# RWKV block inverse: 64x64 diagonal blocks side by side, instead of 128x128 matrices

### Which function is being tuned?

```python
def step(state, inp):
    r_t, w_t, k_t, v_t, a_t, b_t = inp
    sa = jnp.einsum('bhij,bhj->bhi', state, a_t)
    state = (state * w_t[:, :, None, :] + sa[..., None] * b_t[:, :, None, :]
             + v_t[..., None] * k_t[:, :, None, :])
    return state, jnp.einsum('bhij,bhj->bhi', state, r_t)
```

### Which lines change?

Up to the last level, every head's matrix is kept as its two 64x64 diagonal blocks only: block 0 on partitions 0 to 63, block 1 on partitions 64 to 127. A product is then two matmuls of 64x64 for each head, one with operands on partitions 0 to 63 and output on PSUM partitions 0 to 63, one with both on 64 to 127. X and its transpose lie beside each other in w_XX; a level computes the update of both (the second as another product of P1 and X transposed), and VectorE adds both in one operation on 128x512. The transposes and their copies are gone. The mask products are made by VectorE for all heads in one operation of 128x512, into one of four buffers. The last level's P1 is written to PSUM partitions 64 to 127. The diff, without the table of the semaphores' counts:

```diff
@@ -136,7 +136,7 @@
 
 
 
-CONSTS = [("ident", 128), ("neghalf", 1), ("ucent", 256), ("mask4", 512), ("merge", 128 * 7), ("rest", 128),
+CONSTS = [("ident", 128), ("neghalf", 1), ("ucent", 256), ("mask4", 512), ("merge", 64 * 6), ("ident64", 64), ("rest", 128),
           ("ones", 128), ("headones", 128), ("swap", 128), ("cos", 256), ("sin", 256),
           ("decay", 1024), ("zeta", 8), ("xi", 8), ("headsel", 2), ("iota8", 8), ("slot", 128)]
 FIRST_CONSTS = 129
@@ -173,9 +173,11 @@
     c["mask4"] = np.concatenate([strict, incl, strict, incl], 1)
     c["ident"] = np.eye(P)
     merge = []
-    for b in (1, 2, 4, 8, 16, 32, 64):
-        merge.append((s // (2 * b) == t // (2 * b)) & (s % (2 * b) < b) & (t % (2 * b) >= b))
+    own_t = 64 * (s // 64) + np.arange(64)[None, :]
+    for b in (1, 2, 4, 8, 16, 32):
+        merge.append((s // (2 * b) == own_t // (2 * b)) & (s % (2 * b) < b) & (own_t % (2 * b) >= b))
     c["merge"] = np.concatenate(merge, 1)
+    c["ident64"] = (s == own_t)
     c["rest"] = (s > t)
     c["ones"] = np.ones((P, P))
     c["headones"] = (s // DH == t // DH)
@@ -405,10 +407,13 @@
         w_S = area(66, 512).rearrange("p (c n) -> p c n", c=CT)
         w_vd = area(69, 256)
         w_AT = area(16, 4096).rearrange("p (h q n) -> p h q n", h=8, q=4)
-        w_LT = area(32, 1024).rearrange("p (h n) -> p h n", h=8)
-        w_X = area(36, 1024).rearrange("p (h n) -> p h n", h=8)
-        w_XT = area(40, 1024).rearrange("p (h n) -> p h n", h=8)
-        w_P1 = area(44, 1024).rearrange("p (h n) -> p h n", h=8)
+        w_XT = area(32, 1024).rearrange("p (h n) -> p h n", h=8)
+
+
+        w_XX = area(36, 1024).rearrange("p (g x h n) -> p g x h n", g=2, x=2, h=4)
+        w_L = [area(kb, 512).rearrange("p (h n) -> p h n", h=8) for kb in (40, 42, 46, 54)]
+        w_P1 = area(44, 512).rearrange("p (h n) -> p h n", h=8)
+        w_LT = area(52, 512).rearrange("p (h n) -> p h n", h=8)
         w_kt = area(48, 512)
         w_bt = area(50, 512)
         w_w = area(52, 512)
@@ -911,6 +916,14 @@
                         m = tr(b[:, c * P:(c + 1) * P], src[:, c, 0:P], ident)
                     full(m, ("kbt", l, i))
 
+            def blocks(b, at, lhs, rhs):
+
+                for i in range(4):
+                    for p0 in (0, 64):
+                        ps = slice(p0, p0 + 64)
+                        m = mm(b[ps, at + i * 64:at + (i + 1) * 64], lhs(i, ps), rhs(i, ps), start=True, stop=True)
+                return m
+
             def core(l, tt):
 
                 for h in range(HEADS):
@@ -934,56 +947,45 @@
                 for g in range(2):
                     need(pe, "XTi", l, 2 * tt + g + 1)
                     b = open_bank(pe, "A", ("X0", l, tt, g), "Xi", l, 2 * tt + g + 1)
-                    for i in range(4):
-                        m = tr(b[:, i * P:(i + 1) * P], w_XT[:, 4 * g + i, :], ident)
-                    full(m, ("X0", l, tt, g))
+                    full(blocks(b, 0, lambda i, ps: w_XX[ps, g, 1, i, :], lambda i, ps: cst("ident64")[ps, :]),
+                         ("X0", l, tt, g))
                 if tt:
                     gate_rows(l, 1, 1, (1, 2, 3))
-                for v in range(LEVELS):
+                for v in range(LEVELS - 1):
                     for g in range(2):
 
-                        if v == 0:
-                            need(pe, "LT0", l, 2 * tt + g + 1)
-                        elif v < LEVELS - 1:
-                            need(pe, "LTm", l, 8 * tt + 2 * (v - 1) + g + 1)
+                        need(pe, "LTm", l, 6 * tt + (g + 1 if v == 0 else v + 2))
                         if v == 0:
                             need(pe, "Xi", l, 2 * tt + g + 1)
                         else:
-                            need(pe, "Xu", l, 10 * tt + 2 * (v - 1) + g + 1)
+                            need(pe, "Xu", l, 14 * tt + 2 * (v - 1) + g + 1)
                         b = open_bank(pe, "A", ("P1", l, tt, v, g), "P1", l, 12 * tt + 2 * v + g + 1)
-                        for i in range(4):
-                            if v < LEVELS - 1:
-                                m = mm(b[:, i * P:(i + 1) * P], w_LT[:, 4 * g + i, :], w_X[:, 4 * g + i, :],
-                                       start=True, stop=True)
-                            else:
-
-                                m = mm(b[0:64, i * 64:(i + 1) * 64], w_AT[0:64, 4 * g + i, 0, 64:P],
-                                       w_X[0:64, 4 * g + i, 0:64], start=True, stop=True)
-                        full(m, ("P1", l, tt, v, g))
-                        if v:
-
-                            b = open_bank(pe, "A", ("XTC", l, tt, v - 1, g), "XTc", l, 10 * tt + 2 * (v - 1) + g + 1)
-                            for i in range(4):
-                                m = tr(b[:, i * P:(i + 1) * P], w_X[:, 4 * g + i, :], ident)
-                            full(m, ("XTC", l, tt, v - 1, g))
+                        full(blocks(b, 0, lambda i, ps: w_L[v % 4][ps, 4 * g + i, :], lambda i, ps: w_XX[ps, g, 0, i, :]),
+                             ("P1", l, tt, v, g))
                     for g in range(2):
 
                         need(pe, "P1", l, 12 * tt + 2 * v + g + 1)
-                        if v > 0:
-                            need(pe, "XTc", l, 10 * tt + 2 * (v - 1) + g + 1)
-                        if v < LEVELS - 1:
-                            name, sig, k = ("XU", l, tt, v, g), "Xu", 10 * tt + 2 * v + g + 1
-                        else:
-                            name, sig, k = ("XTU", l, tt, g), "XTu", 2 * tt + g + 1
-                        b = open_bank(pe, "A", name, sig, l, k)
-                        for i in range(4):
-                            if v < LEVELS - 1:
-                                m = mm(b[:, i * P:(i + 1) * P], w_XT[:, 4 * g + i, :], w_P1[:, 4 * g + i, :],
-                                       start=True, stop=True)
-                            else:
-                                m = mm(b[0:64, i * 64:(i + 1) * 64], w_P1[64:P, 4 * g + i, 0:64],
-                                       w_XT[64:P, 4 * g + i, 64:P], start=True, stop=True)
-                        full(m, name)
+                        b = open_bank(pe, "A", ("XU", l, tt, v, g), "Xu", l,
+                                      14 * tt + (2 * v + g + 1 if v < 4 else 8 + 3 * g + 3))
+                        blocks(b, 0, lambda i, ps: w_XX[ps, g, 1, i, :], lambda i, ps: w_P1[ps, 4 * g + i, :])
+                        full(blocks(b, T, lambda i, ps: w_P1[ps, 4 * g + i, :], lambda i, ps: w_XX[ps, g, 1, i, :]),
+                             ("XU", l, tt, v, g))
+                for g in range(2):
+
+                    need(pe, "Xu", l, 14 * tt + 8 + 3 * g + 1)
+                    b = open_bank(pe, "A", ("P1", l, tt, LEVELS - 1, g), "P1", l, 12 * tt + 2 * (LEVELS - 1) + g + 1)
+                    for i in range(4):
+                        m = mm(b[64:P, i * 64:(i + 1) * 64], w_AT[0:64, 4 * g + i, 0, 64:P], w_XX[0:64, g, 0, i, :],
+                               start=True, stop=True)
+                    full(m, ("P1", l, tt, LEVELS - 1, g))
+                for g in range(2):
+                    need(pe, "P1", l, 12 * tt + 2 * (LEVELS - 1) + g + 1)
+                    need(pe, "Xu", l, 14 * tt + 8 + 3 * g + 3)
+                    b = open_bank(pe, "A", ("XTU", l, tt, g), "XTu", l, 2 * tt + g + 1)
+                    for i in range(4):
+                        m = mm(b[0:64, i * 64:(i + 1) * 64], w_P1[64:P, 4 * g + i, :], w_XT[64:P, 4 * g + i, 64:P],
+                               start=True, stop=True)
+                    full(m, ("XTU", l, tt, g))
                 need(pe, "vtok", l, 2)
 
                 def heads_product(name, sig, terms, state):
@@ -1618,18 +1620,12 @@
                 for tt in range(TT):
                     for g in range(2):
                         b = bank(act, ("X0", l, tt, g))
-                        up(copy(w_X[:, 4 * g:4 * g + 4, :], b[:, :].rearrange("p (h n) -> p h n", h=4)), "Xi")
+                        up(copy(w_XX[:, g, 0], b[:, 0:T].rearrange("p (h n) -> p h n", h=4)), "Xi")
                     for v in range(LEVELS):
                         for g in range(2):
                             b = bank(act, ("P1", l, tt, v, g))
-                            if v < LEVELS - 1:
-                                up(copy(w_P1[:, 4 * g:4 * g + 4, :], b[:, :].rearrange("p (h n) -> p h n", h=4)), "P1")
-                            else:
-                                up(copy(w_P1[64:P, 4 * g:4 * g + 4, 0:64],
-                                        b[0:64, 0:256].rearrange("p (h n) -> p h n", h=4)), "P1")
-                            if v:
-                                b = bank(act, ("XTC", l, tt, v - 1, g))
-                                up(copy(w_XT[:, 4 * g:4 * g + 4, :], b[:, :].rearrange("p (h n) -> p h n", h=4)), "XTc")
+                            ps = slice(0 if v < LEVELS - 1 else 64, P)
```

(39 more changed lines are left out.)

### Where does the old version spend its time?

One profiled execution on the slowest core, in us unless ns is written; L12 is line 12 of the kernel. 1 busy time (PEld: TensorE's weight loads), 2 busy tenths in 40 slices (PEclk: granted clock), 3 DMA queues, 4 the chain that ended last, 5 costly groups with the idle time before them and its releaser, 6 DMA issues.

```text
span 2080.6 us, 29590 instructions
## 1 busy us (share of the span) xinstructions
PE 1982.6 (95%) x10924; PEld 1705.2 (82%) x10924; DVE 1596.8 (77%) x1878; ACT 1256.3 (60%) x1488; POOL 80.3 (4%) x90
## 2 busy tenths in 40 slices
PE   7998999899989998999789999999999999999996
PEld 7997988699979886888678888788878878788785
DVE  6768456565548776466489999999989999899996
ACT  5445245344446453254268787787877777777784
POOL 0010220000000011110000000000000000000000
PEclk9999999999989999999789999999999999999999
DMA  7342016445343432117269999998999989899992
GB/s 274 118 162 88 35 41 244 161 163 202 124 169 122 142 122 81 41 41 274 81 238 368 325 377 347 330 380 322 371 341 340 380 321 372 310 374 351 341 384 104
DMA packets 212834, 486.90 MB, mean 234 GB/s; under 512 B 10528, under 2 KB 14752, under 8 KB 212544
## 3 DMA queue, kind: packets, MB, share of 16 engines
q1 hardware_dynamic: 207936, 481.37, 63.9%
q10 hardware_dynamic: 4736, 3.40, 0.6%
HBM read 483.69 MB, written 1.05 MB: 233 GB/s over the span
## 4 chain that ended last, share of the span: by engine, by line
PE 81%; DVE 8%; issue 5%; ACT 4%; POOL 1%; DMA 0%; DVEq 0%; ACTq 0%; POOLq 0%
PE bank L1281 9%; PE bank L1283 9%; PE bank L1282 8%; PE bank L1274 4%; PE bank L1276 4%; PE bank L1275 4%; PE bank L611 2%; PE bank L613 2%; PE bank L612 2%; PE bank L1163 2%; PE bank L1165 2%; PE bank L1166 2%; DVE split L2404 2%; PE bank L598 2%; PE bank L600 2%
## 5 line engine op out<-in xcount | busy, mean ns | idle before, releaser
L2404 DVE TENSOR_TENSOR split<-slab,split 128x1024 fp32r<-128x1024 f32 x672 | 799.1, 1219 | 48.1 <-ACT split L1769 28.2
L1769 ACT CAST split<-slab 128x1024 fp32r<-128x1024 f32 x672 | 697.0, 1050 | 153.9 <-PE bank L1283 94.5
L1281 PE MATMUL bank<-split 128*128 128x512 f32 x896 | 356.7, 398 | 12.8 <-DVE split L2404 12.8
L1283 PE MATMUL bank<-split 128*128 128x512 f32 x896 | 350.9, 392 | 0.0
L1282 PE MATMUL bank<-split 128*128 128x512 f32 x896 | 349.8, 390 | 0.0
L2119 DVE TENSOR_TENSOR split<-slab,split 128x1024 fp32r<-128x1024 f32 x122 | 148.4, 1224 | 130.6 <-ACT split L1650 129.8
L1650 ACT CAST split<-slab 128x1024 fp32r<-128x1024 f32 x122 | 126.9, 1048 | 165.7 <-PE bank L1166 61.1
L1281 PEld LDWEIGHTS bank<-split 128*128 128x128 f32 x896 | 168.8, 188 | 51.1 <-DVE split L2404 17.3
L1283 PEld LDWEIGHTS bank<-split 128*128 128x128 f32 x896 | 168.6, 188 | 36.6
L1459 ACT CAST slab_r<-slab 128x1024 fp32r<-128x1024 f32 x116 | 121.0, 1051 | 126.5 <-PE bank L600 86.2
L1282 PEld LDWEIGHTS bank<-split 128*128 128x128 f32 x896 | 168.9, 189 | 33.2
(11 more groups left out here) (361 smaller groups left out, 3386.4 us busy)
## 6 DMA issues: line engine op xcount, KB each, us to landing
slab<-in_moe_wg SPq DMA_DIRECT2D x112, 1024.0 KB, 7.2
slab<-in_moe_wu SPq DMA_DIRECT2D x112, 1024.0 KB, 7.4
slab<-in_moe_wd SPq DMA_DIRECT2D x112, 1024.0 KB, 7.1
slab<-in_w_in SPq DMA_DIRECT2D x32, 2048.0 KB, 7.9
slab<-in_w_branch SPq DMA_DIRECT2D x6, 2048.0 KB, 8.0
slab<-in_ffn_wg SPq DMA_DIRECT2D x5, 2048.0 KB, 7.7
slab<-in_ffn_wu SPq DMA_DIRECT2D x5, 2048.0 KB, 7.7
slab<-in_ffn_wd SPq DMA_DIRECT2D x5, 2048.0 KB, 7.8
```

The source lines that it names most:

```text
L1281: mm(out[:, :], e_xh[:, par, kt, :], hi[:, ws], start=kt == 0, stop=False)
L1283: m = mm(out[:, :], e_xh[:, par, kt, :], lo[:, ws], start=False, stop=kt == KT - 1)
L1769: up(copy(ring(i)[0], e_raw[h % RAW][:, (i % 2) * QUARTER:(i % 2 + 1) * QUARTER]), "m_hi")
L2404: up(TTo(lo, e_raw[h % RAW][:, (i % 2) * QUARTER:(i % 2 + 1) * QUARTER], plain(hi), ALU.subtract), "m_lo")
```

### How fast was the old version?

| | |
|---|---|
| median of 3 runs | 2085.4 us (2084.32 to 2086.68) |
| profiled execution, its own time | 2082.46 us |
| its span | 2080.6 us |
| granted TensorE clock, mean | 0.978 |
| TensorE matmul busy | 1982.6 us (95%), 10924 matmul records |
| TensorE weight load busy | 1705.2 us (82%) |
| VectorE busy | 1596.8 us (77%) |
| ScalarE busy | 1256.3 us (60%) |
| GpSimd busy | 80.3 us (4%) |
| chain that ended last | TensorE 81%, VectorE 8%, issue 5%, ScalarE 4%, GpSimd 1% |

### What was predicted before the run?

TensorE was taken to bound the recursion, then, with overlap, a loop through the other engines; about 0.9 us saved on 16 levels, near 14 us, and nothing elsewhere, gave 2071 us, range 2060 to 2108.

### Faster or slower?

Faster: a run takes 0.57% less time than it did.

Over 20 runs each, the changed kernel took 2076.52 us (median; 2063.70 to 2084.78) and the kernel before 2086.61 us (2081.91 to 2094.82). The ratio is 0.9943, with a 95% interval of 0.9925 to 0.9962: about 10 us faster. The profiled execution of the changed kernel took 2068.48 us, near the fast end of its runs; so the two profiles differ by 13.9 us of span and overstate the gain.

A forecast was written before the change was run, and what follows sets the result against it.

The forecast's parts named there:

- That corners overlap: In the doubling levels, 64x64 products on opposite corners run beside each other, so 96 records make about 3.2 us, not 6.3.
- The loop of a level, 3.6 to 3.9 us: In each doubling level, P1, its copy, the double product and the 0.7 us addition form a loop, instead of 4.61 us.
- The gain from the levels, 14 us, and nothing from the first ones: About 0.9 us saved on each of 16 doubling levels, near 14 us; nothing on the four first levels, which lack transposes.
- The pace on one corner, 66 ns: On one array corner a 64-row record starts every 66 ns, from eight records in 0.68 us; 96 make 6.3 us.
- the case against: Pairs or weight loads run one after another: levels cost 1.7 us more, first levels 2.4, kernel 2114 us; slower 0.28.
- Nothing from the second chunk's wait: In the second chunk the 2.47 us wait for GpSimd's mask goes, but VectorE's centring and normalising delays additions about as long.
- That nothing outside the inverses changes: The forecast counted savings only in the inverses' levels, near 14 us, with no term for the rest of the kernel.

### Why the prediction held, and which of its steps missed

The kernel went from 2086.6 us to 2076.5 us, 10.1 us faster; the forecast was 2071 us, 14 us faster, with a range of 2060 to 2108.

**The main cause.** Two 64x64 matmuls that write different halves of the array's columns overlap, so the inverse of block pairs costs TensorE less although it has over twice as many matmuls. Records start every 33 ns in pairs and every 57 ns when all of them are put on one corner. An undisturbed level of the doubling fell from 4.61 to 3.38 us and the four inverses from 119.2 to 93.9 us, 25.3 us less. Outside the inverses the kernel then gave back over half of it (10.1 us are left in the medians), most of that by a lower granted clock.

**That corners overlap: right, though for a wider reason.** It was read from 64-row matmuls that alternate between the partition halves and write different banks; those write all 128 columns and differ in their rows alone, and eight of them took 1.13 us. In pairs on opposite corners the overlap holds with both outputs in one bank. But different rows aren't needed: with both matmuls of a pair reading partitions 0 to 63 and writing different column halves the pace was 33 ns as well. No run had 64x64 pairs that differ in their rows alone. The Trainium skill, "TensorE: Matmul & The Clock Gate", Part 3 (The mechanism), says that a weight load overlaps matmuls in flight only when its row group differs, and also lets one be pulled ahead when it goes to the background weight buffer; that run had one row group and weight loads at the 33 ns pace, so here the measurement decides against the first of the two. The Trainium skill, "TensorEngine Tiling (Array Packing)", Gotcha 1: PSUM Pressure, has row tiles unable to reach one PSUM bank at the same time; in the changed kernel they write the two partition halves of one bank, and the pace is 33 ns all the same, so the measurement shows no such limit between the halves.

**The loop of a level, 3.6 to 3.9 us: right in kind, too long in size.** The prediction had TensorE held up by P1, its copy, the double product and VectorE's addition in a row. TensorE does seem to wait for the addition, but only 0.24 us a level, since the two groups of heads cover the rest for each other, and an undisturbed level takes 3.38 us. Layer 0's first chunk reached the forecast figure, with (223.26 - 205.19) / 5 = 3.61 us on the mean, but 1.54 us of that chunk were idle time with no releaser in the trace.

**The gain from the levels, 14 us, and nothing from the first ones: too small.** The time between the starts of ScalarE's copies of P1 gives a level's length in either kernel. By that, the sixteen levels that were counted gave 17.3 us, the four first levels, which were put at nothing, 2.8 us (from 3.85 to 3.13 us each), and X0 and the last level, also put at nothing, the remaining 5.2 us.

**The pace on one corner, 66 ns: too slow a figure.** It came from a burst of eight records. A long row of records on one corner ran at 57 ns. It entered only the case against, in which nothing overlaps and the kernel takes 2114 us, 29 us more than before; that case lay outside the range of 2060 to 2108 although slower had a chance of 0.28. With all pairs on one corner the kernel took 2158.9 us, 72 us more than the kernel before beside it, at a mean clock of 0.9455: this case, too, had no term for the clock.

**Nothing from the second chunk's wait: right.** The forecast was that the wait for GpSimd's mask goes and that VectorE's centring and normalising hold TensorE up about as long. In layer 1 the second chunk took, from the first P1 on, 4.4 us longer than the first before the change (30.6 against 26.2) and 4.6 us longer after (23.9 against 19.3). In layer 0 the difference fell from 4.3 to 2.3 us, but only because the first chunk there had the idle time without a releaser. In the changed kernel the chain runs over VectorE, broken by no TensorE step from 262.06 to 272.73. Part of it, start us, us and what:

```profile
262.06 0.70 DVE arena L2160
...
266.57 1.21 DVE arena L2160 x2
...
272.04 0.69 DVE arena L2151
272.74 0.69 issue
273.43 3.81 PE bank L924 x112
```

Each of VectorE's operations on 128x512 takes 0.70 us there, where some took 1.46 us while GpSimd worked beside it. Who makes the masks is still worth nothing over the kernel: with GpSimd making them for the blocks the kernel took 2072.9 us, and the changed kernel beside it 2074.7 us.

**That nothing outside the inverses changes: wrong, and the largest miss.** The sum had no term for the clock. Over runs on one chip the mean granted clock was 0.9688 with the change and 0.9753 without. In the profiled executions the same products behind the last inverse took 26.5 us at a mean clock of 0.81, where they had taken 21.6 us at 1.00. Weighted with their clocks the two kernels are 26 us apart, and in mean time only 13 us over those runs. The forecast total is near by luck, because two misses cancel: the inverses gained 11 us more than was counted, and about as much was lost outside them, most of it to the clock.

**What lowers the clock.** Over the means of whole runs it goes with the 64x64 products, not with the rest of the change: with the transposed matrix's own product at 128x128 alone it was 0.9758, with the blocks and the masks back on GpSimd 0.970, with the corners issued one after the other 0.9707. TensorE's waits in the inverse are not what it takes: with all products on one corner TensorE was busy throughout the windows of the inverse, and the mean was 0.9455. With both matmuls of a pair on the same 64 rows the clock fell inside the inverse, to 0.940 over the kernel. Adding full-width products of constants to every level did not bring it back (0.966). Where the lower clock lands differs from one execution to the next: in the slowest of the four with 128x128 products it also lay behind the last inverse (busy times and records as above, then the clock of 0.79):

```profile
925.60:950.00 24.40, 23.05 (x120) 20.91 (x120) 9.16 (x14) 7.87 (x14) 1.83 (x2) 0.79 0.01 2
```

So the means are the evidence, and the stretch behind the inverse is an example. Which property of the products counts stays open.

A smaller part of what was given back lies in the experts. Their loop jumps back three times, and there ScalarE starts 3 us late. In the profiled executions TensorE waited up to 3.1 us for it with the change and up to 1.6 us without, and one such wait was followed by a dip of the clock:

```profile
1285.00:1295.00 10.00, 6.92 (x25) 5.22 (x24) 6.37 (x7) 7.37 (x8) 0.00 (x0) 0.83 0.48 161
```

From the experts' first product to the end the one profiled execution is 3.6 us longer. No run took it apart, and it may be no more than where the code happens to lie.

### What carries over to other kernels?

Products of 64x64 run at 1.7 times the pace when neighbours write different halves of the array's columns, so a block structure can pay even where it doubles the number of instructions; alternate the halves in the order of issue, since four products of one and then four of the other lost 12 us. Price such a change by the distance between record starts and by the loop through the other engines, not by counting records. Read a loop's length from a stretch that nothing disturbs, and in more than one place: one layer showed 3.8 us for a level and the other 3.4. And compare the granted clock of whole runs: here a stage became 25 us shorter and the kernel only 10, with a lower clock outside that stage.

### What did the runs show of the hardware?

- Two 64x64 matmuls on the same 64 rows and on different column halves overlap as well as two on opposite corners: 33 ns from one record to the next, against 57 ns on one corner.
- They need not be neighbours: with eight records of one corner ahead of eight of the other the pace was 40 ns, not 57.
- Pairs that wrote the two partition halves of one PSUM bank kept the 33 ns pace.
- The same number of records on half the rows brought the clock down inside the inverse (0.50 from 215.3 to 232.4 us). Eight full-width records of constants added to each level, 1.24 us of it, left the mean low (0.966).
- The mean clock fell with 64x64 products (0.969 to 0.971, against 0.975 to 0.976 with 128x128) and further with all of them on one corner (0.9455), although TensorE was busy throughout its windows there.
- VectorE's operations on 128x512 took 0.70 us by themselves, and some took 1.46 us while GpSimd worked beside them.
- Eight records of a burst on one corner had looked slower (66 ns) than a long row of them (57 ns).
